# One later entry for the keys' slot and one for the memory slots in the ring of a streamed decoder layer

## The diff under test

Two constants that say at which entry of the stream slots join the ring.

```diff
-MORE_S0 = RPOS[("w", WQ0 + 1)]
-MORE_M0 = RPOS[("w", UP0 + 9)]
+MORE_S0 = RPOS[("w", WQ0 + 6)]
+MORE_M0 = RPOS[("w", UP0 + 12)]
 MORE_L0, MORE_P0 = MORE_M0 + MORE_M, MORE_M0 + MORE_M + 1
```

## The computation

```python
def reference(...):
    h = x
    h = h + hybrid_mixer(rmsnorm(h, g_mix), w_in, b_forget, g_fox, g_moba, w_out)
    h = h + memory_cross_attention(rmsnorm(h, g_cross), rmsnorm(mem, g_mem), w_q_mem, w_kv_mem, w_o_mem)
    h = h + conv_glu_ffn(rmsnorm(h, g_ffn), w_up, conv_w, conv_b, w_down)
    return rmsnorm(h, g_final)

def memory_cross_attention(a, mem_n, w_q, w_kv, w_o):
    q = a @ w_q
    k, v = split(mem_n @ w_kv)
    p = softmax(q @ k.T * CROSS_HEAD_DIM ** -0.5)      # 4 heads
    return (p @ v) @ w_o
```

## Baseline

| what | value |
|---|---|
| time, median of 2 runs | 333.32 us (332.91 to 333.74) |
| the profiled execution's own time | 333.31 us |
| its span on the slowest core (core 7) | 331.5 us |
| spans of the 8 cores | 323.3 to 331.5 us |
| TensorE busy | 315.4 us (95%) |
| VectorE busy | 241.4 us (73%) |
| ScalarE busy | 208.9 us (63%) |
| stream queue | 75.73 MB, 69.6% of 16 DMA engines' span |
| mean DMA rate | 230 GB/s |
| an entry in `more`, issue to landing | 13.8 us (median) |

### Its profile

How to read it: one execution, slowest core, us unless ns; L and a number is a source line. 1 busy time by engine, 2 the same in 40 slices (tenths; PEclk the granted TensorE clock), 3 DMA queues, 4 the chain that set the end, 5 groups by cost and what they waited for, 6 DMA issues and landing times.

```text
span 331.5 us, 4977 instructions; the slowest of 8 cores (323.3 to 331.5 us)
## 1 busy us (share of the span) xinstructions
PE 315.4 (95%) x1759; PEld 237.4 (72%) x1759; DVE 241.4 (73%) x454; ACT 208.9 (63%) x371; POOL 32.6 (10%) x69
## 2 busy tenths in 40 slices
PE   7699899999999999999999999999999999999891
PEld 5476269899888689999995776996456556656540
DVE  2524877764688746566679978877398999979985
ACT  3647347646663445445539593676699999967742
POOL 3002960010010201402100000000000000000000
PEclk9799799999999999999999999999999999999998
DMA  6999691340744271238455999978999999999921
GB/s 129 279 282 292 229 358 78 127 129 12 241 129 127 78 304 56 76 124 321 144 238 187 307 305 344 326 310 254 273 322 365 324 333 318 294 356 336 356 116 32
DMA packets 21573, 76.31 MB, mean 230 GB/s; under 512 B 2411, under 2 KB 2539, under 8 KB 21549
## 3 DMA queue, kind: packets, MB, share of 16 engines
q1 hardware_dynamic: 21469, 75.73, 69.6%
q0 software_dynamic: 80, 0.26, 0.3%
HBM read 75.72 MB, written 0.26 MB: 229 GB/s over the span
## 4 chain that ended last, share of the span: by engine, by line
PE 79%; DVE 9%; DMA 7%; ACT 2%; issue 1%; SPq 1%; DVEq 0%; ACTq 0%
PE bank L1562 18%; PE bank L1564 18%; PE bank L1563 18%; PE bank L1595 11%; DVE w_l L549 5%; PE bank L1861 4%; DMA h<-own 4%; PE bank L1862 3%; PE bank L1606 3%; DMA raw<-stream 3%; PE bank L1669 1%; PE bank L1670 1%; SPq L630 1%; DVE g_c L1456 1%; ACT w_h L543 1%
## 5 line engine op out<-in xcount | busy, mean ns | idle before, releaser
L549 DVE TENSOR_TENSOR w_l<-raw,w_h 128x1024 fp32r<-128x1024 f32 x49 | 59.4, 1229 | 17.1 <-ACT w_h L543 17.0
L543 ACT ACTIVATE w_h<-raw 128x1024 fp32r<-128x1024 f32 x49 | 50.2, 1051 | 8.1 <-DMA raw<-stream 5.3
L549 DVE TENSOR_TENSOR w_l<-more,w_h 128x1024 fp32r<-128x1024 f32 x36 | 43.3, 1222 | 6.2 <-ACT w_h L543 6.1
L543 ACT ACTIVATE w_h<-more 128x1024 fp32r<-128x1024 f32 x36 | 37.2, 1053 | 3.0 <-DMA more<-stream 2.4
L1562 PE MATMUL bank<-w_h,x_l 128*128 128x256 f32 x128 | 36.7, 287 | 0.0
L1564 PE MATMUL bank<-w_h,x_h 128*128 128x256 f32 x128 | 35.9, 281 | 0.0
L1563 PE MATMUL bank<-w_l,x_h 128*128 128x256 f32 x128 | 35.9, 281 | 0.0
L1562 PE MATMUL bank<-w_h,a_l 128*66 128x512 f32 x72 | 33.3, 463 | 0.2 <-DVE a_l L1339 0.2
L1564 PE MATMUL bank<-w_h,a_h 128*66 128x512 f32 x72 | 28.3, 394 | 0.0
L1563 PE MATMUL bank<-w_l,a_h 128*66 128x512 f32 x72 | 28.3, 393 | 0.0
L1562 PE MATMUL bank<-x_h,w_l 128*128 128x512 f32 x64 | 26.4, 413 | 0.0
(11 more groups left out here) (251 smaller groups left out, 738.7 us busy)
## 6 DMA issues: line engine op xcount, KB each, us to landing
raw<-stream SPq DMA_DIRECT2D x72, 512.0 KB, 9.4
more<-stream SPq DMA_DIRECT2D x44, 512.0 KB, 13.8
more_m<-stream SPq DMA_DIRECT2D x12, 512.0 KB, 14.8
k_s<-stream SPq DMA_DIRECT2D x5, 512.0 KB, 15.8
raw<-stream SPq DMA_DIRECT2D x6, 256.0 KB, 7.8
lg<-stream SPq DMA_DIRECT2D x3, 512.0 KB, 17.2
pr<-stream SPq DMA_DIRECT2D x3, 512.0 KB, 18.2
cst<-consts SPq DMA_DIRECT2D x1, 364.5 KB, 12.0
```

The source lines that it names most:

```text
L543: nc.scalar.activation(cut_slot(c)[0], entry(r), ACT.Copy).then_inc(rounded, 1)
L549: nc.vector.tensor_tensor(o_l, entry(r), o_h.bitcast(F32), ALU.subtract).then_inc(split, 1)
```

## A guess before measuring

TensorE was taken to bound the kernel where the change acts, and the stream to bound the last stage until VectorE binds. About 2.3 us would be got back: 333.3 - 2.3 = 331.0 us, range 328.5 to 333.5 us.

## Measured

Run time went down by 0.98%.

| | before | after |
|---|---|---|
| median | 333.03 us (10 runs) | 330.17 us (11 runs) |
| ratio | | 0.9902, 95% interval 0.9878 to 0.9926 |
| profiled execution | 333.31 us, span 331.5 us | 329.19 us, span 327.4 us |
| spans of the 8 cores | 323.3 to 331.5 us | 323.9 to 327.4 us |

The kernel is about 1% faster: 0.0098 x 333 = 3.3 us, with 2.5 to 4.1 us as the interval's ends. Executions in which some cores were granted a lower clock (345.99 and 367.41 us here) are in the medians of this document and not in its ratios.

What follows compares the result with a forecast made beforehand.

Steps and rivals of the forecast that it cites:

- nothing is won on the spot, only a lead: At 172 to 176 and 222 to 225 us TensorE is busy and DMA idle, so only the stream runs ahead.
- the last stage is bound by the stream: From 290 us the DMA share is 1.00 at 324 to 347 GB/s, and ScalarE waits 2.94 us for one entry.
- entries 85 and 86 fill the hole at 222 us: Both go out before 222 us, at 1.6 us an entry, filling a DMA hole of 2.6 us.
- Together the stream may be 4 us ahead: Lead from both filled holes, some 2 us from the first; from entry 94 on it can only be kept.
- a hole remains at entry 60: Entries 57 to 59 go out before 172 us, but 60 needs the direct WO0 used; lead some 2 us.
- the lead pays only until VectorE binds: At the end, VectorE idles 2.3 us of 290 to 300 us and almost nothing of 300 to 310 us.
- The mis-sized term: The gain in the last stage: about 2.3 us got back and little more, from 333.3 to 331.0 us.
- The way to a slower kernel: An entry needed near 228 us, or WO0's slot, holds the queue longer; w_up starts late, near 335 us.

## Review

### Why the prediction was right

The prediction gave 331.0 us, with 328.5 to 333.5 us; measured were 330.17 us against 333.03 us, ratio 0.9902 (0.9878 to 0.9926).

The main cause: in the old kernel SyncE's in-order queue stood at an entry whose slot wasn't free (until 222.47 us for the memory slots) while TensorE worked on, and the stream came late to the last stage, where VectorE waited for it. On the slowest core the DMA share of 222 to 225 us was 0.14 before and 0.92 after, and VectorE's busy time of 290 to 300 us rose from 7.72 to 9.93 us. That lateness is all that the old kernel lost there was shown by leaving the old order as it was and fetching only 64 of 1024 columns of four later entries, so that the stream was some 6 us ahead: the stretch from the issue of entry 54 (at about 160 us) to the store of the output, 161.4 to 164.8 us in the old kernel's trace, then took 161.4 to 161.5 us on all eight cores, as in the changed kernel (161.4 to 161.6 us). In the same series of runs the old kernel with only the keys' slot moved (ratio 0.9997) took 161.4 to 165.0 us.

Step by step:

- That nothing is won on the spot, only a lead: right. TensorE was busy through both stretches in which the DMA engines had stood idle (the holes at 172 to 176 us and 222 to 225 us), before and after. The first hole, filled alone (only the keys' slot joined later), gave a ratio of 0.9997 (0.9981 to 1.0014). The lead was idled away in front of entry 85, the first one into the memory slots.
- That the last stage is bound by the stream: right for five of eight cores. The other three took 161.4 to 161.6 us for the stretch in the old kernel too. The DMA share of 1.00 from 290 us, from which the prediction read it, was no sign of it, as it was 0.98 and 1.01 in the changed kernel.
- That entries 85 and 86 fill the hole at 222 us: right, with entry 87 as a third that the prediction left out, and this is the part that pays. With the memory slots alone joining later the ratio was 0.9954 (0.9938 to 0.9969) on a chip where the old kernel took 330.56 us, and six of eight cores reached 161.4 to 161.6 us. The other two took 162.3 us, with a granted clock of 0.81 near their end, and VectorE waited for ScalarE there no longer than on the six (1.6 us).
- "Together the stream may be 4 us ahead": right in size. In the first 66 us from entry 54 the DMA engines stood idle for 9.4 us before and 5.6 us after, in the mean of the cores. With the keys' slot alone moved it was 9.1 us, with the memory slots alone 7.3 us. The prediction added the two holes without saying that they are worth so unequal an amount; what the keys' slot is worth in time beside the memory slots wasn't measured.
- That a hole remains at entry 60: right. SyncE waited 6.8 us, until 176.34 us, for TensorE to use the first entry of the output projection, whose slot entry 60 takes, and the DMA share of 176 to 180 us was 0.58.
- That the lead pays only until VectorE binds: right in direction. With the stream of the changed kernel another 6 us ahead, the stretch stayed at 161.4 to 161.6 us, and VectorE's splits (w_l) made up 61% of the chain that ended last in 270 to 312 us on core 1. But VectorE isn't alone there: with 4.0 us of its work left out as well, the stretch fell only to 160.6 to 160.7 us, and TensorE's matmuls made up the chain.
- The mis-sized term is the gain itself: 2.3 us was the idle time of VectorE in one window on one core. In the stretch from entry 54 to the store that core gained 164.11 - 161.45 = 2.7 us. Core 1, with VectorE idle for 3.2 of the same 10 us, gained 164.83 - 161.41 = 3.4 us. The ratio stands for 3.3 us, with 2.5 to 4.1 us as its interval, and the medians differ by 2.9 us. The time is that of the slowest core of each execution, so the cores that lost most should have been read too, not only the one that ended last in one profile. That the difference comes from them is likely and not shown.
- The way to a slower kernel, a feed of w_up that starts late, didn't occur: on core 7 entry 93 went out 62.8 us after entry 54, where it was 64.7 us before, and entries 85 to 92 were no later than before either.

What stays open is how much the gain varies between chips and executions. In a repeat of the changed kernel it took 329.57 us against 332.18 us (ratio 0.9923, 0.9894 to 0.9951), and two of its cores still took 162.5 and 162.9 us for the stretch. There ScalarE waited for landings for 6.0 and 6.4 us from 66 to 160 us after entry 54's issue, though the DMA engines of these two cores had stood idle for only 4.6 and 2.6 us of the first 66 us. So the length of the holes alone doesn't tell which core is late, and what else does wasn't found.

### What to carry to other kernels

In a stream with one in-order queue, a new buffer should join where its old tenant is already gone; an entry that waits for it holds back all those behind it, whose slots may be free. In this kernel such a hole cost nothing where it stood, as the engines had enough in hand, and was paid where the stream was the limit. Filling the first hole only widened the next one: look at the last hole ahead of the stream-bound stage first. To price the lateness before changing anything, fetch less of a few entries and see where the next engine's limit lies.

### What the runs showed of the hardware

Which cores lose was not expected. In the profile of the old kernel, in each pair of cores (0 and 1, 2 and 3, 4 and 5, 6 and 7) the one that reached entry 54 later took longer from there: 164.8 beside 161.4, 163.9 beside 161.6, 163.9 beside 162.4, 164.1 beside 161.5 us. When only the keys' slot had been moved, all four pairs did the same (164.0 beside 161.6, 165.0 beside 162.0, 162.8 beside 161.5, 163.3 beside 161.4 us), where in two of the pairs the other core was behind. In each of the eight profiles and in each of the four pairs the core that reached entry 54 later moved less data in the 66 us from there on: 277 to 281 GB/s beside 291 to 293 GB/s in the old kernel, 291 to 296 beside 298 to 302 GB/s in the changed one. It isn't a rule for the loss of time: in the repeat of the changed kernel core 7 reached entry 54 0.26 us ahead of core 6 and took longer, 162.9 beside 161.5 us. The Trainium skill, "HBM Reference", section "Specifications (TRN2)", says that the two cores of a domain share its bandwidth, about 358 GB/s each when both stream. The rates of 324 to 347 GB/s at a DMA share of 1.0 in 290 to 310 us agree with such a share, although single slices of 8.3 us reached 365 GB/s. No run here tried whether the cores paired above are the two of a domain, nor why the core behind moves less.

Also, a DMA share of 1.0 all through 225 to 310 us didn't mean that the DMA bounds the time. On core 7 of the changed kernel's first profile it was 0.98 to 1.01 in these windows, and a run with some 6 us less of transfers took the same stretch. The old kernel, which did lose time to the stream, had 0.96 to 1.03. The waits of ScalarE for landings do tell who lost time. Summed from 66 to 160 us after entry 54's issue they came to at most 4.7 us on every core that took 161.6 us or less for the stretch, and to 5.5 to 8.5 us on every core that took longer, in the profiles of the old kernel, of the one with only the keys' slot moved, and of the changed kernel, twice.
